# Running sums of scaled tiles: accumulating SBUF-to-SBUF DMAs in place of GpSimd additions

### What does this kernel compute?

```python
# first block, layer l: nine modulation vectors of 1024
c_act = jax.nn.silu(c)
mod = jnp.split(c_act @ w_ada[l] + b_ada[l], 9, axis=-1)
h = modulate(rms_norm(x, ffn1_norm[l]), mod[0], mod[1])
x = x + 0.5 * (1 + mod[2]) * swiglu(h, ffn1_w_gu[l], ffn1_w_down[l])
# ... a mixer with mod[3..5], a second SwiGLU with mod[6..8]
# second block, layer i: six modulation vectors of 1024
mod = jax.nn.silu(c_2) @ mod_w[i] + mod_b[i]
```

### What does the change do?

The scaled tile is no longer added by a `tensor_tensor` of GpSimd; GpSimd issues a DMA from the tile's buffer to the running sum with addition as its operation. From the third tile on, the DMA before must have landed before the next one is issued. The load of tile t+2 is now issued behind the accumulation of tile t, and the next job's second tile is loaded once the last accumulation of this one has landed.

```diff
                 for t in range(KT):
+                    at_tile = KT * (turn.vectors + n) + t
+                    pool.wait_ge(sg.sem(f"mod_loaded{at_tile % 3}"), 16 * (at_tile // 3 + 1))
+                    w, c = mod_w[:, at_tile % 3, :], cact[:, c0 + t:c0 + t + 1]
+
+                    done(pool.tensor_scalar(acc if t == 0 else w, w, c, 1.0, ALU.mult, ALU.mult), "mod_step")
+                    pool.wait_ge(sg.sem("mod_step"), sg.count["mod_step"])
+                    if t >= 2:
+                        wait(pool, "mod_summed", (s, j, t - 1))
+                    if t == KT - 1:
+                        done(pool.dma_start(acc, w, accum_op=ALU.add), "mod_summed", (s, j), 16)
+                    elif t:
+                        done(pool.dma_start(acc, w, accum_op=ALU.add), "mod_summed", (s, j, t), 16)
                     if t + 2 < KT:
                         fetch(n, t + 2)
                     elif n + 1 < len(jobs):
+                        if t == KT - 1:
+                            wait(pool, "mod_summed", (s, j))
                         fetch(n + 1, t + 2 - KT)
-                    at_tile = KT * (turn.vectors + n) + t
-                    pool.wait_ge(sg.sem(f"mod_loaded{at_tile % 3}"), 16 * (at_tile // 3 + 1))
-                    w, c = mod_w[:, at_tile % 3, :], cact[:, c0 + t:c0 + t + 1]
-                    if t == 0:
-                        done(pool.tensor_scalar(acc, w, c, 1.0, ALU.mult, ALU.mult), "mod_step")
-                        pool.wait_ge(sg.sem("mod_step"), sg.count["mod_step"])
-                        continue
-
-                    done(pool.tensor_scalar(w, w, c, 1.0, ALU.mult, ALU.mult), "mod_step")
-                    pool.wait_ge(sg.sem("mod_step"), sg.count["mod_step"])
-                    if t < KT - 1:
-                        done(pool.tensor_tensor(acc, acc, w, ALU.add), "mod_step")
-                        pool.wait_ge(sg.sem("mod_step"), sg.count["mod_step"])
-                    else:
-                        done(pool.tensor_tensor(acc, acc, w, ALU.add), "mod_summed", (s, j))
```

### What does the profiler show before the change?

How to read it: one execution, slowest core, us unless ns; L and a number is a source line. 1 busy time by engine, 2 the same in 40 slices (tenths; PEclk the granted TensorE clock), 3 DMA queues, 4 the chain that set the end, 5 groups by cost and what they waited for, 6 DMA issues and landing times.

```text
span 3128.4 us, 39373 instructions
## 1 busy us (share of the span) xinstructions
PE 3091.2 (99%) x14397; PEld 2509.4 (80%) x14397; DVE 1805.3 (58%) x2456; ACT 1202.2 (38%) x1818; POOL 1022.6 (33%) x722
## 2 busy tenths in 40 slices
PE   6999999999999999999999999999999999999999
PEld 5888877788888888877788888777888888888887
DVE  6554466665446443366665456446776778575443
ACT  4333246432223222246532233455433342443332
POOL 4996000069911830000069810000799101040000
PEclk8999999999999999999999999999999999999999
DMA  6665334267634643333266634212666345343332
GB/s 244 205 205 157 93 88 127 74 190 210 205 99 122 203 127 92 98 88 76 74 188 207 207 101 136 68 54 68 195 207 207 99 130 111 95 142 100 94 94 94
DMA packets 581129, 420.43 MB, mean 134 GB/s; under 512 B 41717, under 2 KB 541252, under 8 KB 579864
## 3 DMA queue, kind: packets, MB, share of 16 engines
q1 hardware_dynamic: 542116, 287.93, 31.5%
q0 software_dynamic: 35456, 124.01, 13.5%
q10 hardware_dynamic: 3444, 7.02, 0.8%
HBM read 413.10 MB, written 8.68 MB: 135 GB/s over the span
## 4 chain that ended last, share of the span: by engine, by line
PE 95%; DVE 2%; ACT 1%; DMA 1%; issue 0%; SPq 0%; DVEq 0%; ACTq 0%
PE bank L327 29%; PE bank L329 28%; PE bank L328 28%; PE bank L1572 2%; PE bank L1586 1%; PE bank L1613 1%; PE bank L363 1%; PE bank L365 1%; PE bank L364 1%; DMA mod_w<-in_w_ada 1%; DVE tmp L457 1%; DVE w_lo L308 0%; DVE h_lo L467 0%; PE bank L3148 0%; PE bank L1600 0%
## 5 line engine op out<-in xcount | busy, mean ns | idle before, releaser
L327 PE MATMUL bank<-h_hi,w_hi 128*128 128x512 f32 x2624 | 1035.3, 395 | 4.9 <-DVE h_lo L467 3.1
L329 PE MATMUL bank<-h_hi,w_lo 128*128 128x512 f32 x2624 | 1023.4, 390 | 0.0
L328 PE MATMUL bank<-h_lo,w_hi 128*128 128x512 f32 x2624 | 1022.6, 390 | 0.0
L308 DVE TENSOR_TENSOR w_lo<-raw,w_hi 128x1024 fp32r<-128x1024 f32 x414 | 603.2, 1457 | 578.7 <-ACT w_hi L291 576.9
L291 ACT ACTIVATE w_hi<-raw 128x1024 fp32r<-128x1024 f32 x414 | 437.8, 1057 | 786.4 <-PE bank L329 786.3
L327 PEld LDWEIGHTS bank<-h_hi,w_hi 128*128 128x128 f32 x2624 | 492.0, 188 | 122.8 <-issue 10.9
L329 PEld LDWEIGHTS bank<-h_hi,w_lo 128*128 128x128 f32 x2624 | 491.8, 187 | 105.6
L328 PEld LDWEIGHTS bank<-h_lo,w_hi 128*128 128x128 f32 x2624 | 492.3, 188 | 100.3 <-issue 0.5
L760 POOL TENSOR_TENSOR mod_acc<-mod_acc,mod_w 128x1024 f32<-128x1024 f32 x168 | 444.5, 2646 | 14.7
L327 PE MATMUL bank<-hid_hi,w_hi 128*128 128x512 f32 (+1 forms) x1068 | 414.9, 388 | 0.4
L329 PE MATMUL bank<-hid_hi,w_lo 128*128 128x512 f32 (+1 forms) x1068 | 413.1, 387 | 0.0
(11 more groups left out here) (433 smaller groups left out, 3276.9 us busy)
## 6 DMA issues: line engine op xcount, KB each, us to landing
raw<-in_ffn_w_gu SPq DMA_DIRECT2D x176, 512.0 KB, 4.5
mod_w<-in_w_ada POOLq DMA_DIRECT2D x128, 512.0 KB, 4.0
mod_w<-in_mod_w POOLq DMA_DIRECT2D x96, 512.0 KB, 4.2
raw<-in_ffn_w_in SPq DMA_DIRECT2D x88, 512.0 KB, 3.8
raw<-in_ffn_w_down SPq DMA_DIRECT2D x64, 512.0 KB, 3.5
raw<-in_w_in SPq DMA_DIRECT2D x34, 512.0 KB, 3.7
raw<-in_ffn_w_out SPq DMA_DIRECT2D x32, 512.0 KB, 3.5
raw<-in_ffn_w_down SPq DMA_DIRECT2D x32, 384.0 KB, 3.2
```

Of the source, the lines that this page charges most:

```text
L308: loop(nc.vector.tensor_tensor(w_lo[:, u % 2, :], raw[:, u % 2, :], w_hi[:, u % 2, :].bitcast(F32), ALU.subtract), "split_lo", times)
L327: nc.tensor.matmul(dst, a_hi, b_hi, start=start, stop=False)
L328: nc.tensor.matmul(dst, a_hi, b_lo, start=False, stop=False)
L329: return nc.tensor.matmul(dst, a_lo, b_hi, start=False, stop=stop)
```

### How long did it take before?

| what | value |
|---|---|
| median of 2 runs | 3131.94 us (3131.25 to 3132.64) |
| span of the profiled execution | 3128.4 us |
| TensorE busy | 3091.2 us (99%) |
| VectorE busy | 1805.3 us (58%) |
| ScalarE busy | 1202.2 us (38%) |
| GpSimd busy | 1022.6 us (33%) |
| read from HBM | 413.10 MB |

### What was predicted before the run?

TensorE, busy 99% of the span, was taken to bound the kernel. Stops of 220 us in four six-job stages and 23 us in the three-job stage gave 3132 + 243 = 3375 us, range 3190 to 3660 us.

### Faster or slower?

Change in run time: +8.2%.

The changed kernel takes 3389.62 us (median of 2 runs, 3389.48 to 3389.76) against 3131.94 us: a ratio of 1.082, 95% interval 1.0789 to 1.0852, or 257.7 us more. The profiled execution has a span of 3387.6 us and a mean granted TensorE clock of 0.96.

A forecast was written before the change was run, and what follows sets the result against it.

The forecast's parts named there:

- GpSimd's time was worth nothing: Whole kernel: TensorE is busy 99% of the span, so freeing GpSimd gains nothing; its time counts only when a sum comes late.
- The places for the sums: Six-sum SwiGLU stage: VectorE takes sums about every 33.5 us, GpSimd finishes one every 38.1 us, so no room is left.
- The length of a job: One modulation sum on GpSimd: 7 x 6.5 + 6 = 51.5 us with accumulating DMAs, 13.5 us more than before.
- seven links of 6.5 us: Accumulations within a job: each takes 6.2 us to landing and 0.3 us to react before the next.
- the head: Start of each job, its second tile fetched late: about 4 us of load and 1.5 us of scaling, entered as 6 us.
- Stopped TensorE: Late sums stop TensorE: 55 us in each of four six-job stages, about 23 us in the three-job stage, one-job stage nothing.
- The other side: Accumulations land in about 4.4 us, jobs stay at 39 us, the kernel takes about 3140 us; chance of "same" 0.14.

### Why was the prediction right in its mechanism, and what it left out?

**The cause.** The change makes one modulation sum take 51.4 us in place of 38.1 us, VectorE's fixed places for the first five sums of a stage come about every 32.7 us, and VectorE, waiting in program order (277.4 us for sums), withholds the low halves of the weights from TensorE. TensorE stopped for 219.9 us, and the same matmuls took 38.7 us longer: together the whole loss of 257.7 us. With the accumulating DMAs kept but VectorE no longer waiting for the sums, the kernel took 3163.42 us in place of 3389.62 us; with GpSimd's additions kept and a job stretched to 49.9 us by multiplications by 1.0, it took 3384.58 us without any accumulating DMA. Of the 31.5 us left in the first of these two, 28.9 us are one stop, in which VectorE waits for two loads that GpSimd issues after its sums. So it is the lateness of the sums, not the DMAs' traffic: in a stage of the first run TensorE was busy 309.93 of 310 us beside DMA engines at a share of 0.97.

**GpSimd's time was worth nothing.** It was forecast that the 525.6 us of additions lay off the critical path and that only the end of a sum counts. GpSimd's busy time fell from 1022.6 to 640.6 us, and the kernel lost 257.7 us.

**The places for the sums.** They were read as one every 33.5 us, from the first transpose to the fifth (1643.0 to 1777.1 us). The fifth had waited 3.4 us there, so the places themselves are (1777.1 - 3.4 - 1643.0) / 4 = 32.7 us apart. No term of the sum used the 33.5 us. The sixth place comes 60.9 us after the fifth transpose (at 1838.0 us), and in the changed kernel no sixth transpose waits.

**The length of a job.** It was put at 51.5 us, seven links of 6.5 us and 6 us at the head; it measured 51.4 us. In the job from 740.4 to 792.3 us six links took 6.6 us each and the last landing with its reaction 6.5 us, a little more than forecast, and the head 5.4 us, a little less. In a link, what lies between a landing and the next issue was put at 0.3 us and is nearer 0.5 us. These errors cancel. With plain copies in place of accumulations a job took 42.4 us, so the estimate that an addition costs more than a copy was needed. The engine time says the same, by an estimate: the queue's 28.7% of 3387.6 us, less the 422 us that it took before the change (13.5% of 3128.4 us), leaves 2.8 us on all engines for each of 196 accumulations, and the same sum for plain copies (20.2% of 3197.9 us) gives 1.1 us each. The Trainium skill, "Collectives: The Full Stack" (The bandwidth ceiling), says of a ReduceScatter that its add in the DMA engines needs two source reads; the estimated ratio of 2.5 here agrees in direction. That each accumulation must have landed before the next is issued follows from "DMA: Bandwidth & Descriptors" of the Trainium skill (Rules for kernel authors): a write that lands between an accumulation's read and its write of the same bytes is lost. No run here tried to overlap them.

**Stopped TensorE.** It was put at 55 us in each of four stages with six sums and 23 us in the one with three, 243 us. Measured, stage by stage: 42.3, 51.8, 19.8 (the one with three), 55.0 and 50.7 us, 219.6 us. The term was 23 us too large. The forecast gave all four stages the slack of the one whose fifth transpose had already waited 3.4 us before the change (here 55.0 us). In the first stage the fifth sum was ready at 249.2 us for a transpose at 257.4 us, 8.2 us ahead, and TensorE lost 12.7 us less there.

**The step that failed.** The forecast took TensorE's loss to be its stops alone and put nothing for a slower clock behind them. After a stop of 16.1 us its granted clock was 0.50, for about 4 us, before it was 1.00 again: about 2 us lost behind this one. Over the kernel matmul busy time grew by 38.7 us for the same matmuls, 1.8 us for each of 22 stops. With the job stretched on GpSimd it grew by 45.7 us; with the transposes waiting for no sum it stayed at 3092.4 us against 3091.2 us before. That the total of 3375 us came within 15 us of 3389.62 us is in part luck: this missing term of 38.7 us and the stops, taken 23 us too long, offset each other.

**The other side** was that an accumulation lands in about 4.4 us, a job stays at 39 us and the kernel takes about 3140 us. 4.4 us is the shortest landing in the trace, but plain copies, landing in 4.5 us at the median, made a job of 42.4 us and a kernel of 3200.00 us. The sum that gave 39 us (seven links of landing and 0.3 us, and 6 us) gives 39.6 us for them and was too low: a link took (1652.4 - 1618.8) / 6 = 5.6 us there, in which GpSimd also waited for tiles, 89.4 us over the kernel. That way out would have needed a shorter landing still.

### What carries over to other kernels?

Before giving work of an idle engine to another, read when its result is wanted, not how busy the engine is: here GpSimd was busy 33% and yet its sums came every 38.1 us into places 32.7 us apart, so that little slack was left and TensorE paid for most of the rest. A chain of dependent DMAs is priced by issue to landing, not by the time that it takes of the DMA engines (2.8 us each by the estimate above): 5.7 us each at the median, against about 2.6 us for the addition it replaced. A stop of TensorE costs its length and then the slow clock behind it, so add the busy time's growth to the waits.

### What did the runs show of the hardware that I had not expected?

An accumulating 512 KB DMA from SBUF to SBUF took 0.91 us to issue on GpSimd and 5.7 us to land, 4.4 us at the least; the same copy without addition took 0.57 us and 4.5 us. A tile load issued right behind an accumulation on the same queue landed after 6.4 us, right behind a plain copy after 5.4 us, and after 4.0 us before the change.

DMA engines at a share of 0.97 did not slow TensorE in the run without waits for the sums, where it was busy 309.93 of 310 us: the weights of a unit landed early enough.

VectorE's low-half subtraction (L308) takes 1457 ns on average in the kernel before, 1306 ns with the accumulating DMAs, and 1555 ns with the nine more GpSimd operations for each job; the instruction is the same. The Trainium skill, "SBUF — State Buffer" (SBUF: two separate sides), says that VectorE with two SBUF inputs, against a GpSimd operation that reads SBUF, takes a shared pair of ports exclusively, so one of them waits. The three means agree in direction: they rise with GpSimd's busy time of 1022.6, 640.6 and 1320.6 us in the same order. That this is the reason is not shown: with most tile loads left out GpSimd was busy only 541.5 us, and the mean was 1369 ns. The difference costs nothing in the kernel before, where VectorE has waited for ScalarE ahead of the subtraction (576.9 us).
